# Moving low-rank work across groups and squares across the modulation in a two-layer mixer kernel

## The diff under test

- rwkv: the low-rank matmuls of group c + 1, their sigmoids, decay sums and exponentials are issued at the end of group c, between the sums for the group norm; group 0 keeps them in place, after its k projection. On VectorE the low-rank parts of a group are now all ahead of its k mix, one product moves there from GpSimd, and the multiplication by k moves behind the sum `ks`.
- The edge columns of the scaled keys are copied by ScalarE instead of multiplied by one on VectorE. The v projection has a bank of its own choice (bank 1).
- First norm: x is loaded ahead of the constants, the squares are taken ahead of the modulation rows, and the constants come in three parts, the masks later.
- Every norm: the last of eight squares is added by a second matmul. The first two normed tiles are rounded by ScalarE, not by GpSimd.
- Modulation columns (0, 1) are taken after the small projections instead of inside the retention part; the derived vectors of layer 1 at the end of layer 0.

```diff
@@ TensorE @@
-                eng.wait_ge(vec_norm.sem, vec_norm.at("squares added", l, which, KT - 1))
-                mm(ps[:, 0:t1 - t0], ones, work[:, TN + 2560:TN + 2560 + t1 - t0], start=True, stop=True).then_inc(
+                eng.wait_ge(vec_norm.sem, vec_norm.at("squares added", l, which, KT - 2))
+                mm(ps[:, 0:t1 - t0], ones, work[:, TN + 2560:TN + 2560 + t1 - t0], start=True, stop=False)
+                eng.wait_ge(act_norm.sem, act_norm.at("square", l, which, KT - 1))
+                mm(ps[:, 0:t1 - t0], ones, work[:, TN + 512:TN + 512 + t1 - t0], start=False, stop=True).then_inc(
                     out_filled.sem, out_filled.step(("squares summed", l, which)))
...
                 if l == 0:
+                    norm(l, 1)
                     modulation_columns(0, 0)
-                    norm(l, 1)
...
                     if c == 0:
                         eng.wait_ge(act_rwkv.sem, act_rwkv.at("small ready", l))
-                    for d in range(2):
-                        low_rank(c, d)
+                        for d in range(2):
+                            low_rank(c, d)
...
-                    project(big, big_filled, split("rw", l, c, 2), ("rkv", l, c, 2))
+                    project(second, big_filled, split("rw", l, c, 2), ("rkv", l, c, 2))
...
                     sum_over(bones, wk(RW_KS)[:, lo:N], ("bonus", l, c), w)
+                    if c < NT - 1:
+                        for d in range(2):
+                            low_rank(c + 1, d)
                     eng.wait_ge(pool_rwkv.sem, pool_rwkv.at("centred squared", l, c))
@@ VectorE @@
+                def low_rank_parts(c):
+
+                    for d in range(2):
                         eng.wait_ge(act_rwkv.sem, act_rwkv.at("decay sigmoid", l, c, d))
                         G, sg, msk = wk(RW_D[d] + LT), wk(RW_D[d] + WW), kcol(K_SCAN, N)
...
+                    for d in range(2):
+                        B = RW_D[d]
+                        eng.wait_ge(act_rwkv.sem, act_rwkv.at("a sigmoid", l, c, d))
+                        ts(wk(B + KTI), wk(B + BT), pcol(l, "ka", c), dcol(D_OMKA + c), ALU.mult, ALU.add).then_inc(vec_rwkv.sem, vec_rwkv.step())
...
+                def decayed(c):
+
+                    tt(ks, wk(RW_D[0] + KTI)[:, lo:N], wk(RW_D[1] + KTI)[:, lo:N], ALU.add).then_inc(vec_rwkv.sem, vec_rwkv.step())
...
+                        tt(wk(B + BT), wk(B + BT), wk(B + ABT), ALU.mult).then_inc(vec_rwkv.sem, vec_rwkv.step())
...
+                        tt(wk(B + KTI), wk(B + KTI), wk(B + ABT), ALU.mult).then_inc(vec_rwkv.sem, vec_rwkv.step())
...
                     for d in range(2):
-                        decay_sums(d)
-                    for d in range(2):
...
                         tt(wk(B + KTI), wk(B + KTI), k, ALU.mult).then_inc(vec_rwkv.sem, vec_rwkv.step())
                         eng.wait_ge(vec_rwkv.sem, vec_rwkv.n)
+                    weights_low(split_at["rw", l, c, 2] + 1)
                     mix(c, r, ("mixed", l, c))
...
-                        tt(KR3[:, :, e:e + 1], kk3[:, :, e:e + 1], over_chunks(kcol(K_ONE, 1), 1), ALU.mult).then_inc(vec_rwkv.sem, vec_rwkv.step())
...
+                    if c < NT - 1:
+                        low_rank_parts(c + 1)
                     eng.wait_ge(act_rwkv.sem, act_rwkv.at("rwkv rms", l, c))
...
-                    weights_low(split_at["rw", l, c, 2] + 4)
+                    if c < NT - 1:
+                        decayed(c + 1)
+                    else:
+                        weights_low(split_at["rw", l, c, 2] + 4)
@@ ScalarE @@
-            eng.dma_start(kc[:, :], con).then_inc(loaded_constants.sem, loaded_constants.step(("constants",), 16))
             eng.dma_start(work[:, X:X + KT * N], xin).then_inc(loaded_x.sem, loaded_x.step(("x loaded",), 16))
+            eng.dma_start(kc[:, K_EPS:NCONST], con[:, K_EPS:NCONST]).then_inc(loaded_constants.sem, loaded_constants.step(None, 16))
+            eng.dma_start(kc[:, 0:K_STRICT], con[:, 0:K_STRICT]).then_inc(loaded_constants.sem, loaded_constants.step(("constants",), 16))
...
+                        if k < 2:
+                            act(normed_hi[:, k, u0:u1], work[:, o + u0 - t0:o + u1 - t0], ACT.Identity,
+                                bias=mods[l][:, sh + k, sg:sg + 1], scale=dcol(ws + 2 * k + sg)).then_inc(
+                                    act_norm.sem, act_norm.step(("normed high", l, which, k) if last else None))
...
+                    squares(0, 1)
                     modulation_rows(0, 0)
-                    weights_high(HIGHS)
                 norm(l, 1)
...
+                    if c < NT - 1:
+                        tables(SIGMOID)
+                        low_rank(c + 1, 0)
+                        low_rank(c + 1, 1)
+                        tables(LOG_EXP)
                     eng.wait_ge(big_filled.sem, big_filled.at("var", l, c))
                     rsqrt(act_rwkv, wk(RW_SCR + 1024)[:, lo:N], big.get("var", l, c)[:, 0:w], 1.0 / 64, "ln", ("rwkv rms", l, c),
                           ("drained", "var", l, c))
-                    tables(SIGMOID)
+                    if c < NT - 1:
+                        decays(c + 1)
+                    else:
+                        tables(SIGMOID)
@@ GpSimd @@
-                    for k in range(KT):
+                    for k in range(2, KT):
                         eng.wait_ge(act_norm.sem, act_norm.at("h tile", l, which, k))
```

More of the change, by code:

```diff
@@ L284, in banks @@
             return Banks(psum, first, n, width, steps, known, loaded_vectors, held)
-        big, first = banks(0, 4), banks(0, 1)
+        big, first, second = banks(0, 4), banks(0, 1), banks(1, 1)
         wide = banks(2, 1, 2)
@@ L520, in _ @@
                         project(dense, dense_filled, split("ret", l, c, 2), ("rg", l, c), lo)
-                    if (what, l, c) == ("A", 0, 3):
-                        modulation_columns(0, 1)
                     if what == "A":
@@ L561, in _ @@
                     project(big, big_filled, split("small", l, j), ("small", l, j), lo if j == 2 else 0)
+                if l == 0:
+                    modulation_columns(0, 1)
                 eng.wait_ge(loaded_small_weights.sem, loaded_small_weights.at("small weights", l))
@@ L602, in _ @@
                         eng.wait_ge(vec_rwkv.sem, vec_rwkv.at("prepared", l, c, d))
+                        eng.wait_ge(act_rwkv.sem, act_rwkv.at("edges", l, c, d))
                         eng.wait_ge(pool_rwkv.sem, pool_rwkv.at("b ready", l, c, d))
@@ L916, in add_squares @@
             def add_squares(l, which, k):
-                if k > 0:
+                if 0 < k < KT - 1:
                     n = N if which == 1 or (which == 2 and l < L - 1) else N - NC
@@ L951, in normed_low @@
             def normed_low(l, which, k):
-                eng.wait_ge(pool_mlp.sem, pool_mlp.at("normed high", l, which, k))
+                if k < 2:
+                    eng.wait_ge(act_norm.sem, act_norm.at("normed high", l, which, k))
+                else:
+                    eng.wait_ge(pool_mlp.sem, pool_mlp.at("normed high", l, which, k))
                 u0, u1 = rspan(l) if which == 2 else (0, N)
@@ L1017, in norm_scale, with vectors_derived @@
                 eng.wait_ge(vec_cond.sem, vec_cond.n)
[L1019 to L1024, removed]
+            def vectors_derived(l):
                 ts(dcol(D_HMU, 15), pcol(l, "mu", 0, 15), 0.5, None, ALU.mult).then_inc(vec_cond.sem, vec_cond.step())
@@ L1036, in _ @@
                 eng.wait_ge(vec_cond.sem, vec_cond.n)
+            eng.wait_ge(loaded_constants.sem, loaded_constants.at("constants"))
+            for l in range(L):
+                lo, w, m0 = first_query(l)
                 if l == 0:
+                    vectors_derived(0)
                     for k in range(KT):
                         add_squares(l, 1, k)
+                    modulation_columns(0, 0)
+                    norm_scale(0, D_WS1, 8, "n1")
                 weights_low(split_at["rv", l, 2])
@@ L1138, in _ @@
                 eng.wait_ge(x_saved.sem, x_saved.at("x saved", l))
+                eng.wait_ge(loaded_masks.sem, loaded_masks.at("masks"))
                 weights_low(split_at["small", l, 2] + 1)
@@ L1144, in _ @@
                     weights_low(min(split_at["small", l, 3] + HIGHS, split_at["rw", l, 0, 2]) + 1)
[L1145 to L1149, removed]
+                else:
+                    modulation_columns(0, 1)
+                ks = wk(RW_KS)[:, lo:N]
+                def low_rank_parts(c):
+                    for d in range(2):
                         eng.wait_ge(act_rwkv.sem, act_rwkv.at("decay sigmoid", l, c, d))
@@ L1177, in _ @@
                         eng.wait_ge(act_rwkv.sem, act_rwkv.at("decays", l, c, d))
+                        tt(wk(B + BT), wk(B + BT), wk(B + ABT), ALU.mult).then_inc(vec_rwkv.sem, vec_rwkv.step())
+                        eng.wait_ge(vec_rwkv.sem, vec_rwkv.n)
```

(95 more changed lines are left out.)

11 lines of the change are left out of this document (1 added, 10 removed).

## The program it belongs to

```python
mod_l = jax.nn.silu(c) @ ada_w[l] + ada_b[l]
h = jnp.concatenate([rms_norm(x_c, norm1_w[l]) * (1.0 + sc1_c) + sh1_c,
                     rms_norm(x_l, norm1_w[l]) * (1.0 + sc1_l) + sh1_l], axis=1)
...
def rwkv7_mixer(...):
    p = p + mu * (shifted - p)
    r, k, v, wd_f, wd_b, ad_f, ad_b, gd = split_sizes(p, RWKV_SIZES)
    ...
    kk = heads(k * k_k, H).astype(f32)
    kk = kk * lax.rsqrt(jnp.sum(kk * kk, axis=-1, keepdims=True) + L2_EPS)
    for d, (wd, ad) in enumerate(((wd_f, ad_f), (wd_b, ad_b))):
        w_raw = -jax.nn.softplus(-(w0[d] + jnp.tanh(wd) @ w_up[d])) - 0.5
        a = jax.nn.sigmoid(a0[d] + ad @ a_up[d])
        k_d = heads(k * (1.0 + (a - 1.0) * k_a), H)
        dirs.append((r_h, heads(-jnp.exp(w_raw.astype(f32)), H), k_d, v_h, kk, heads(a, H)))
    o = bidir_prefix(rwkv7_scan, dirs[0], dirs[1], s0, n_ctx)   # chunked, both directions
    # group norm of o, bonus term, gate
```

## Baseline

| | before |
|---|---|
| median of 3 runs | 2450.27 us (2445.9 to 2450.76) |
| profiled execution | 2445.06 us, span 2443.3 us |
| TensorE matmul busy (PE) | 2190.7 us, 90% |
| VectorE (DVE) | 1338.5 us, 55% |
| ScalarE (ACT) | 972.3 us, 40% |
| GpSimd (POOL) | 421.2 us, 17% |
| PE's share of the chain that ended last | 76% |
| VectorE's share of that chain | 14% |

### One profiled run, no edit

One profiled execution on the slowest core, in us unless ns is written; L12 is line 12 of the kernel. 1 busy time (PEld: TensorE's weight loads), 2 busy tenths in 40 slices (PEclk: granted clock), 3 DMA queues, 4 the chain that ended last, 5 costly groups with the idle time before them and its releaser, 6 DMA issues.

```text
span 2443.3 us, 50283 instructions
## 1 busy us (share of the span) xinstructions
PE 2190.7 (90%) x21274; PEld 1849.4 (76%) x21274; DVE 1338.5 (55%) x1913; ACT 972.3 (40%) x1369; POOL 421.2 (17%) x395
## 2 busy tenths in 40 slices
PE   5988889898999899989999988888888889898998
PEld 1655768677778688868888867677776878897998
DVE  3345665656466634454444465476576545566666
ACT  3534232333354323333323346343343364445544
POOL 1001322313134300010000010142232246100000
PEclk8998999999999999989999989899999989898999
DMA  6522412224111123322232223200000022355553
GB/s 248 209 101 76 157 62 106 96 80 157 62 52 61 61 95 99 134 69 95 98 101 95 95 104 132 80 28 28 11 20 27 12 81 70 106 184 173 179 177 128
DMA packets 64447, 241.33 MB, mean 99 GB/s; under 512 B 7136, under 2 KB 8288, under 8 KB 62816
## 3 DMA queue, kind: packets, MB, share of 16 engines
q1 hardware_dynamic: 62064, 218.66, 26.3%
q10 hardware_dynamic: 2160, 19.46, 2.0%
HBM read 231.80 MB, written 6.29 MB: 97 GB/s over the span
## 4 chain that ended last, share of the span: by engine, by line
PE 76%; DVE 14%; ACT 4%; issue 3%; DMA 1%; POOL 1%; DVEq 0%; ACTq 0%; POOLq 0%; SPq 0%
PE psum L392 17%; PE psum L393 16%; PE psum L394 16%; PE psum L447 10%; PE psum L456 2%; PE psum L767 2%; DMA weight_ring<-in_weights 1%; PE psum L703 1%; PE psum L424 1%; PE psum L425 1%; PE psum L485 1%; PE psum L426 1%; DVE work L1155 1%; DVE weight_ring_parts L968 1%; PE psum L434 1%
## 5 line engine op out<-in xcount | busy, mean ns | idle before, releaser
L392 PE MATMUL psum<-normed_high,weights_high 128*128 128x512 f32 (+1 forms) x1592 | 582.9, 366 | 25.5 <-DVE weight_ring_parts L968 12.6
L393 PE MATMUL psum<-normed_low_part,weights_high 128*128 128x512 f32 (+1 forms) x1592 | 566.3, 356 | 0.0
L394 PE MATMUL psum<-normed_high,weight_ring_parts 128*128 128x512 f32 (+1 forms) x1592 | 565.3, 355 | 0.0
L968 DVE TENSOR_TENSOR weight_ring_parts<-weight_ring,weights_high 128x1024 fp32r<-128x1024 f32 (+1 forms) x327 | 411.3, 1258 | 273.5 <-ACT weights_high L1460 266.4
L1460 ACT ACTIVATE weights_high<-weight_ring 128x1024 fp32r<-128x1024 f32 (+1 forms) x327 | 339.9, 1039 | 190.8 <-PE psum L394 136.7
L392 PEld LDWEIGHTS psum<-normed_high,weights_high 128*128 128x128 f32 x1592 | 311.1, 195 | 85.8 <-issue 27.7
L393 PEld LDWEIGHTS psum<-normed_low_part,weights_high 128*128 128x128 f32 x1592 | 311.3, 196 | 41.0 <-issue 3.9
L394 PEld LDWEIGHTS psum<-normed_high,weight_ring_parts 128*128 128x128 f32 x1592 | 310.7, 195 | 40.4
L447 PE MATMUL psum<-work 64*64 64x64 f32 (+1 forms) x7040 | 243.1, 224 | 30.4 <-issue 10.7
L447 PEld LDWEIGHTS psum<-work 64*64 64x64 f32 x7040 | 232.9, 135 | 48.6 <-issue 35.8
L392 PE MATMUL psum<-hidden_high,weights_high 128*128 128x512 f32 (+1 forms) x512 | 172.4, 337 | 3.7 <-DVE hidden_low L1407 3.7
(11 more groups left out here) (233 smaller groups left out, 3534.7 us busy)
## 6 DMA issues: line engine op xcount, KB each, us to landing
weight_ring<-in_weights SPq DMA_DIRECT2D x407, 512.0 KB, 3.5
x_scratch<-work ACTq DMA_DIRECT2D x2, 2048.0 KB, 8.4
weight_ring<-in_weights SPq DMA_DIRECT2D x16, 256.0 KB, 2.7
work<-x_scratch ACTq DMA_DIRECT2D x2, 2048.0 KB, 8.9
work<-in_ret_constants ACTq DMA_DIRECT2D x2, 1152.0 KB, 13.2
work<-in_x ACTq DMA_DIRECT2D x1, 2048.0 KB, 14.0
constants<-in_constants ACTq DMA_DIRECT2D x1, 1317.5 KB, 8.3
work<-in_small_weights ACTq DMA_DIRECT2D x1, 1152.0 KB, 5.2
```

What stands on the lines that cost most here:

```text
L392: mm(ps, w[0][:, cols], x[0], start=first, stop=False)
L393: mm(ps, w[0][:, cols], x[1], start=False, stop=False)
L394: return mm(ps, w[1][:, cols], x[0], start=False, stop=last)
L968: tt(ring_r[:, i % RING, o], ring[:, i % RING, o], high[:, n % HIGHS, o].bitcast(F32), ALU.subtract).then_inc(vec_split.sem, vec_split.ste ...
```

## Timing with the edit

Change in run time: -0.47%.

| | before | after |
|---|---|---|
| median | 2449.69 us (2445.90 to 2450.76, 4 runs) | 2436.81 us (2431.85 to 2440.20, 4 runs) |
| ratio to before | | 0.9953 (95% interval 0.9938 to 0.9968) |
| profiled execution, span | 2445.06 us, 2443.3 us | 2431.85 us, 2430.0 us |
| TensorE matmul busy | 2190.7 us | 2194.0 us |
| mean granted clock of TensorE | 0.953 | 0.955 |

The kernel became 13 us faster, where 39 us were forecast. The measured time lies 9 us above the upper end of the range.

A forecast was written before the change was run, and what follows sets the result against it. The prediction took TensorE, busy 90% of the span, to bound the kernel. Its terms were 2450 - 30 (six groups) + 4 (first groups) - 11 (start) - 3 (norms, modulation columns) = 2410 us; it predicted 2411 us, range 2398 to 2428.

The forecast's parts named there:

- TensorE bounds the kernel and only its waits count: Whole kernel: TensorE is busy 90% of the span, so only its waits and matmuls moved into or out of its order matter.
- The wait for the prepared keys goes: Rwkv part: TensorE's eight waits for VectorE's scaled keys and queries, 38.3 us in all, 4.8 us each, shrink in later groups.
- TensorE arrives earlier, and the two sides end about level: Rwkv groups 1 to 3: VectorE loses some 8.5 us, TensorE 2.9 us of low-rank matmuls; 5 us gained per group, 30 us for six.
- The first group of each layer loses 2 us: Rwkv group 0: longer VectorE chain before the squared keys and a value projection waiting for one bank cost 2 us each, 4 us.
- The start gives 11 us: Kernel start: with x loaded first the squares go under the weight loads; about all of a 10.1 us wait goes, counted 11 us.
- The last square on TensorE saves 0.5 us a norm: Four later norms: the last square on TensorE saves about 0.5 us in each, within a 3 us term.
- The moved modulation columns give 1 us: Modulation columns: moving them saves 1 us, within the 3 us term shared with the norms.
- The way to a slower kernel: Rwkv group's end: table loads, sigmoids and scans delay the next k mixing, waits stay; 2466 us, slower given 0.03.

## Afterwards

### Why the prediction was right or wrong

The change made the kernel 13 us faster (2449.7 to 2436.8 us), where 39 us were forecast. The main cause of so small a gain is that the low-rank move took away one wait of TensorE and made another of the same size: 38.3 us for the prepared keys went, and 37.8 us for the squared keys, ahead of the value projection, stood in the trace after. With the rwkv part alone put back as before the change, the kernel took 2434.7 us, ratio 0.9949 to before against 0.9953 with it, so the 13 us come from the rest of the change, most of it visibly from the start of the kernel.

- **TensorE bounds the kernel and only its waits count.** Right as to the bound (TensorE was busy 90% of the span before and after). But the waits were not all that counted: in the six stretches between two groups TensorE's idle time fell by 12.2 us, and its busy time for the same matmuls rose by 4.0 us at a lower granted clock.
- **The wait for the prepared keys goes.** Right as far as that wait goes; it is no longer in the trace.
- **"TensorE arrives earlier, and the two sides end about level", with 0.8 us of wait left per group and 30 us gained in six groups.** This step failed. The sum compared TensorE with VectorE only at the end of the stretch and passed over the wait in its middle: the sum of the squared keys stands ahead of the v projection in TensorE's order. The low-rank matmuls (2.9 us) had covered the way from the k projection to the squares, together with r. Without them only r was left (5.4 us, half in layer 1), while that way got longer: the scratch for k came free later, after the scans and products at the group's end, and five more products stood before the k mix. TensorE waited 3.4 us there in each later group of layer 0 and 4.4 us in each of layer 1. In the group looked at closely 1 us for v's weights came behind it, and v then took 8.1 instead of 5.4 us, since the clock had fallen to 1.2 GHz for part of it. The six stretches became 7.9 us shorter, not 30. The proof is the kernel with v ahead of that sum: 2409.2 us, 27.6 us less than the changed kernel, with v at the full clock. Moving only the weight split, which that kernel also did, gave 2433.4 us, inside the noise. The sum also got another bank in that kernel, and the bank wasn't tried alone.
- **The first group of each layer loses 2 us.** Mis-sized. The first groups took 3.7 and 4.0 us more, 7.7 us in all, as much as the other six had gained. In layer 1 it belongs to the move: with the rwkv part put back the first group took 109.4 us there, with the change 114.3 us. Its 8.4 us wait for the squares is the longest of the eight, and all low-rank work stands ahead of the k mix there. In layer 0 it doesn't: with the part put back that group still took 122.1 us, against 117.3 us in the kernel before and 121.0 us with the change.
- **The start gives 11 us.** Roughly right. The first token matmul began at 43.8 instead of 53.0 us; the one at 54.9 us, which the forecast took for the first, is the second, and began 8.7 us earlier. The squares did vanish under the weight loads. What was missed is in the next point, and a weight rounding of 2.15 us that now stands between the root and the first normed tile.
- **The last square on TensorE saves 0.5 us a norm.** Mis-sized, and more than eaten up. In the norm in the middle of layer 0 the lead over the kernel before grew by 2.1 us up to the first scaling of x, and then shrank by 2.4 us. The forecast gave no cost to the first two tiles rounded by ScalarE. They put four more passes of 0.6 us on the engine that feeds the chain, 1.5 us a norm over 512 tokens. With that rounding back on GpSimd the kernel took 2418.0 us, 18 us less than with it (ratio to before 0.9880 against 0.9953). About 6 us of that lie in the norms; the rest came with a better granted clock in later parts, for which no cause was found.
- **The moved modulation columns give 1 us.** Not settled. The lead grew by 3.8 us where they had stood, but the first rwkv group, where they now stand, took 3.7 us more, and 4.8 us more with the rwkv part put back. No run moved them alone.
- **The way to a slower kernel**, that tables, sigmoids and scans at the group's end delay the next k mixing as much as they relieve it, is in part what happened: the k mix came late, and the move was worth nearly nothing. Its 2466 us were too high by far, and the case between it and the forecast was not weighed.

### What to carry to other kernels

When work is taken from ahead of a wait, look for every other wait that the same work was covering, in the order of the waiting engine, and count the cover that is left for each; comparing both engines only at the end of the stretch hides the middle. Where a wait must stay, try independent matmuls (here the v projection) in front of it: that gave 27.6 us here, in the stretches between two groups one third as less waiting and two thirds as a better clock. A helper engine's extra pass is not free because the engine is 40% busy: it costs time where that engine is a link of the chain. And a piece of work that is moved has to be looked at in its new place too: a gain of 3.8 us where the modulation columns had stood says nothing of what they cost where they went.

### What the runs showed of the hardware

A short idle of TensorE costs more than itself. Behind 3.4 and 1.0 us of waiting the granted clock averaged 0.69 over 9.3 us, and the projection there took 2.7 us more (8.1 against 5.4 us).

The clock also moves with a kernel as a whole. With one rounding on another engine the mean went from 0.955 to 0.962, and some 9 us came back in parts whose code was the same. The sixteen runs of the kernel before show how much hangs on it: the fastest took 2438.8 us at a mean clock of 0.958 and the slowest 2458.5 us at 0.950. A difference of that size between two orders of one kernel should be split into waits and clock before it is explained.

A switch of ScalarE's table took 1.28 us, and the next instruction began 0.01 us behind it (a load at 525.57, the next activation at 526.86 us). The Trainium skill (ScalarE: Activation LUTs, What ACT_TABLE_LOAD costs) has about 1283 ns for the load, which the trace shows, and about 1380 ns for a drain with it. No such gap stands at this place of the trace, so here the measurement decides: a switch cost 1.3 us.

A product on VectorE that takes 0.69 us alone took up to 1.66 us (at 547.24 us in the trace after) while GpSimd worked on its own two products (544.96 to 548.36 us). The Trainium skill (SBUF — State Buffer, SBUF: two separate sides) tells of a pair of ports that these two engines share and hold for a whole instruction; the durations agree with it, though no run here took GpSimd's work away to show it alone.
